# Reciprocal roots of the norms on GpSimd, between the weight transfers, in an eight-core decoder layer

### Which function is being tuned?

```
def rms_norm(x, gain):
    xf = x.astype(jnp.float32)
    y = xf * lax.rsqrt(jnp.mean(xf * xf, axis=-1, keepdims=True) + RMS_EPS)
    return (y * gain.astype(jnp.float32)).astype(x.dtype)

h = h + 0.5 * swiglu(rms_norm(h, g_ffn1), w_ffn1_in, w_ffn1_out)
u = rms_norm(h, g_mix);  proj = u @ w_mix_in              # q, k, v, gates, conv input
mixed = concatenate([rms_norm(attn, g_attn_out), rms_norm(conv, g_conv_out)])
h = h + mixed @ w_mix_out
h = h + memory_cross_attention(rms_norm(h, g_xattn), rms_norm(mem, g_mem), w_xq, w_xkv, w_xo)
h = h + 0.5 * swiglu(rms_norm(h, g_ffn2), w_ffn2_in, w_ffn2_out)
return rms_norm(h, g_final)
```

### What was edited?

The 12 VectorE instructions of each "newton" and "newtonM" step are gone. In their place stand two GpSimd instructions on the same small tile: `tensor_scalar` (mean plus epsilon) and `tensor_tensor` with the operation `pow` against a constant tile `mhalf` of -0.5. They count on a new semaphore, `pool_norm`. GpSimd's program now walks the slots too: ahead of the roots of slot k it issues every weight load with `gone` below k. SBUF addresses are rounded to 32 bytes where they were rounded to 64, to make room for `mhalf`; the order and the waits of the loads among themselves stay the same.

```
@@ dve_program
-        def newton(key, f, n, nfeat, after, *names):
-            ...
-                if kind == "newton":
-                    ...
-                    newton(nk, sm[i], n_width(nk), D, [("ss", nk, c) for c in range(n_width(nk))], ("root", nk))
-                elif kind == "newtonM":
-                    ...
+        e.memset(mhalf[:, :], -0.5).then_inc(*dve_const.tick(("mhalf",)))
@@ pool_program
-        for gone, begun, key, landed, under in tile_loads():
+        def root(key, f, n, nfeat, after, *names):
+            for s in seen.need(*after, ("mhalf",)):
+                e.wait_ge(*s)
+            e.tensor_scalar(out=f[:, 1, 0:n], in0=f[:, 0, 0:n], scalar1=1.0 / nfeat, scalar2=RMS_EPS,
+                            op0=ALU.mult, op1=ALU.add).then_inc(*pool_norm.tick(("mean", key)))
+            for s in seen.need(("mean", key)):
+                e.wait_ge(*s)
+            e.tensor_tensor(out=f[:, 2, 0:n], in0=f[:, 1, 0:n], in1=mhalf[:, 0:n], op=ALU.pow).then_inc(
+                *pool_norm.tick(*names))
+
+        def load(key, landed, under):
             for s in seen.need(*[("tileread", k) for k in under]):
                 e.wait_ge(*s)
             t = views[key]
             e.dma_start(out=t[:, :, :], in_=tile_src(key).rearrange("p (k n) -> p k n", n=t.shape[2])).then_inc(
                 *landed.tick(("tile", key)))
+
+        loads = tile_loads()
+        for k in range(NS):
+            while loads and loads[0][0] < k:
+                load(*loads.pop(0)[2:])
+            for step in steps[k]:
+                kind, a = step[0], step[1:]
+                if kind == "newton":
+                    nk, = a
+                    root(nk, sm[r_sm.of(nk)], n_width(nk), D, [("ss", nk, c) for c in range(n_width(nk))], ("root", nk))
+                elif kind == "newtonM":
+                    H, part = a
+                    root(("M", H, part), mx[2 * (H % 2) + part], 4, 512,
+                         [("ssc", H, 3)] if part else [("ssa", H, blk) for blk in range(4)], ("rootM", H, part))
+        for t in loads:
+            load(*t[2:])
```

More of the change, by code:

```diff
@@ L398, in build_program @@
     top = [16512]
-    SB_END = 229376
+    SB_END = 229344
     def at(name, shape, dt, addr):
@@ L404, in room @@
     def room(nbytes):
-        addr = (top[0] + 63) // 64 * 64
+        unit = 32
+        addr = (top[0] + unit - 1) // unit * unit
         top[0] = addr + nbytes
@@ L456, in build_program @@
     sinkb = sb("sinkb", [128, 8], BF16)
+    mhalf = sb("mhalf", [128, 4], F32)
     sm = [sb(f"sm{i}", [128, 4, 4], F32) for i in range(6)]
@@ L469, in build_program @@
     tf_addr = room(tf_size)
-    tm_addr = (top[0] + 63) // 64 * 64
-    tm_size = (SB_END - tm_addr) // 64 * 64
+    tm_addr = (top[0] + 31) // 32 * 32
+    tm_size = (SB_END - tm_addr) // 32 * 32
     assert tm_size >= 10240, tm_size
@@ L517, in build_program @@
     dve_conv = sig("dve_conv_step")
+    pool_norm = sig("pool_norm_step")
     dve_soft = sig("dve_softmax_step")
@@ L521, in build_program @@
              pe_full, act_gate, act_norm, act_out, act_prob, act_tab, dve_const, dve_ffn, dve_norm, dve_rope,
-             dve_conv, dve_soft, dve_out]
+             pool_norm, dve_conv, dve_soft, dve_out]
     B = Banks()
@@ L1308, in dve_program @@
                 kind, a = step[0], step[1:]
-                if kind == "newton":
-                    nk, = a
-                    i = r_sm.of(nk)
-                    newton(nk, sm[i], n_width(nk), D, [("ss", nk, c) for c in range(n_width(nk))], ("root", nk))
-                elif kind == "xn":
+                if kind == "xn":
                     scale(*a)
```

### What did one profiled run look like?

One profiled execution on the slowest core, in us unless ns is written; L12 is line 12 of the kernel. 1 busy time (PEld: TensorE's weight loads), 2 busy tenths in 40 slices (PEclk: granted clock), 3 DMA queues, 4 the chain that ended last, 5 costly groups with the idle time before them and its releaser, 6 DMA issues.

```text
span 3201.0 us, 47931 instructions; the slowest of 8 cores (3165.6 to 3201.0 us)
## 1 busy us (share of the span) xinstructions
PE 2860.4 (89%) x15556; PEld 1415.5 (44%) x15854; DVE 1726.8 (54%) x3940; ACT 948.6 (30%) x1968; POOL 248.4 (8%) x471
## 2 busy tenths in 40 slices
PE   3899698989889998899989999899988999989996
PEld 2545344534444444344544445444454445445442
DVE  4354366456546554665446645575545655654534
ACT  3202233233323142342323323332323332432111
POOL 0100000000000000000000010000000000000000
PEclk9999899999999999999999999999999999999998
DMA  6644746565395455565577455574557547443652
GB/s 150 109 93 70 192 73 135 102 123 99 66 236 96 98 99 129 147 149 109 85 178 170 96 98 123 139 169 98 99 116 188 129 70 161 89 89 87 168 91 71
DMA packets 111698, 383.30 MB, mean 120 GB/s; under 512 B 13408, under 2 KB 15072, under 8 KB 111456
## 3 DMA queue, kind: packets, MB, share of 16 engines
q0 software_dynamic: 67248, 230.95, 43.3%
q1 hardware_dynamic: 44208, 149.26, 13.4%
HBM read 559.04 MB, written 52.04 MB: 191 GB/s over the span
## 4 chain that ended last, share of the span: by engine, by line
PE 68%; DVE 14%; issue 8%; DMA 6%; ACT 3%; DVEq 1%; SPq 0%; ACTq 0%; POOL 0%; POOLq 0%
PE ps L630 63%; DVE xn L1161 4%; DMA xst<-h 2%; ACT junk L949 1%; DMA hM<-h 1%; DVE sg L1104 1%; DVE sm L1143 1%; DVE sm L1147 1%; PE ps L765 1%; DVE sm L1150 1%; PE ps L673 1%; PE ps L780 1%; DMA xst<-x 1%; ACT pT L1006 1%; DVE hF L1170 1%
## 5 line engine op out<-in xcount | busy, mean ns | idle before, releaser
L630 PE MATMUL ps<-uF,wt 128*128 128x512 bf16 x5474 | 1279.4, 383 | 44.4 <-DVE sg L1104 34.0
L630 PEld LDWEIGHTS ps<-uF,wt 128*128 128x128 bf16 x5632 | 550.8, 99 | 682.9 <-issue 71.7
L630 PE MATMUL ps<-wt,act 128*128 128x512 bf16 x2739 | 632.1, 385 | 4.9 <-issue 1.1
L928 ACT ACTIVATE sg<-ps 128x512 f32<-128x512 f32 (+1 forms) x374 | 216.2, 578 | 1076.8 <-PE ps L630 1010.0
L630 PEld LDWEIGHTS ps<-wt,act 128*128 128x128 bf16 x2816 | 277.7, 99 | 327.7 <-issue 20.7
L630 PE MATMUL ps<-uM,wt 128*128 128x512 bf16 x1551 | 369.1, 381 | 14.4 <-ACT pT L1006 6.7
L1104 DVE SCALAR_TENSOR_TENSOR sg<-sg,ps 128x512 f32<-128x512 f32 (+1 forms) x374 | 246.8, 660 | 242.3 <-ACT sg L928 240.9
L1119 DVE SCALAR_TENSOR_TENSOR hF<-ps,hF 128x512 f32<-128x512 f32 x256 | 176.9, 691 | 346.5 <-PE ps L630 332.2
L1112 DVE TENSOR_TENSOR act<-sg,ps 128x512 bf16<-128x512 f32 x352 | 242.2, 688 | 151.7 <-PE ps L630 133.3
L673 PE MATMUL ps<-cbf,xn 128*128 128x128 bf16 x1056 | 96.9, 247 | 208.2 <-DVE xn L1161 199.9
L630 PEld LDWEIGHTS ps<-uM,wt 128*128 128x128 bf16 x1600 | 149.8, 98 | 180.4 <-issue 16.8
(11 more groups left out here) (153 smaller groups left out, 2190.7 us busy)
## 6 DMA issues: line engine op xcount, KB each, us to landing
wt<-w_ffn_in POOLq DMA_DIRECT2D x176, 512.0 KB, 7.5
wt<-w_ffn_out POOLq DMA_DIRECT2D x64, 512.0 KB, 6.3
hF<-x SPq DMA_DIRECT2D x32, 512.0 KB, 12.3
h<-hF SPq DMA_DIRECT2D x32, 512.0 KB, 12.8
hM<-h SPq DMA_DIRECT2D x32, 512.0 KB, 11.1
wt<-w_cx POOLq DMA_DIRECT2D x32, 512.0 KB, 6.0
wt<-w_mo POOLq DMA_DIRECT2D x32, 512.0 KB, 5.9
wt<-w_xq POOLq DMA_DIRECT2D x32, 512.0 KB, 6.3
```

The costliest lines, as they stand in the source:

```text
L630: m = e.matmul(out, lhsT=a, rhs=b, start=i == 0, stop=i == len(pairs) - 1)
L928: e.activation(out=t[:, 0:n], in_=ps[:, B.of(unit), 0:n], func=AF.Tanh, scale=0.5).then_inc(*act_gate.tick(("sg", unit)))
```

### How fast was the old version?

| what | us |
|---|---|
| median of 3 runs | 3205.85 |
| lowest and highest run | 3199.62, 3219.25 |
| span of the profiled execution, slowest core (0) | 3201.0 |
| spans of the eight cores in it | 3165.6 to 3201.0 |
| TensorE busy | 2860.4 (89%) |
| VectorE busy | 1726.8 (54%) |
| ScalarE busy | 948.6 (30%) |
| GpSimd busy | 248.4 (8%) |

### Faster or slower?

Change in run time: -4.9%.

In some executions of either kernel the cores of one die or of both run at a lower granted clock and take longer; ratios and times here leave these out (three of the six of the changed kernel, whose median over all six is 3115.84 us). The changed kernel took 3046.38, 3055.93 and 3056.84 us, the kernel before 3199.62 us and up: a ratio of 0.9509, with a 95% interval of 0.9469 to 0.955. On the 3205.85 us of before that is 3048 us, where 3050 was forecast. The profiled execution has a span of 3044.8 us on its slowest core, core 1; the eight spans are 3012.1 to 3044.8.

What follows compares the result with a forecast made beforehand. TensorE bounds the kernel, about 60% of its idle time being one wait on root, scaling, transpose. Savings 63 + 11 + 22 + 10 + 12 + 23 + 14 = 155 us from 3201.0 gave 3046, by the median 3051, forecast 3050 (range 3005 to 3090).

Steps and rivals of the forecast that it cites:

- The root, L = 1.1 us: On GpSimd, from the sum's arrival to the root: 1.1 us, range 0.5 to 3, where Newton took 3.2.
- 30 long waits x 2.1 = 63, and 11 for early ones: TensorE's waits over 2.1 us before first transposes: each saves 2.1; some ten, with sums there early, save 1.1 more.
- the wait moves to the loads of blocks: Rival: late norms wait for loads of xst or hM instead, leaving a gain of 64 us, time 3142; chance 0.08.
- 25 short waits, 22 us, and the second ones, 10 us: Before transposes: shorter waits of first groups end wholly, 22 us; a third of the pairs' second groups' waits goes, 10.
- Other waits on VectorE, 23 us: TensorE's three smaller waits on VectorE, 45.7 us together, from its backlog, much of it Newton's: half goes, 23 us.
- The clock, 14 us: Mean granted clock rises from 0.970 to 0.975 with shorter TensorE pauses, saving 14 us of 2860.
- its throughput is not the price: VectorE, busy 54% of the span: a root counts only where TensorE, or the end, waits behind it.
- The tail, 12 us: After the last addition, eight scalings run without four roots between them: 13 us, of which 12 taken.
- The queue, nothing: GpSimd's queue of roots and loads: delay of loads behind roots costed at nothing, covered by distance to first use.
- The port, up to 18 us: If GpSimd cannot read SBUF during a scaling, 16 second norms of pairs save less: at most 18 us longer.
- The slower rival: Root on GpSimd too long: break-even at L = 4.6 us, 58 us slower (3264) by L = 6; chance 0.05.
- VectorE's busy time, 195 us less: Sign in the changed kernel's profile: VectorE has 1188 instructions fewer and some 195 us less busy time.

Runs made afterwards that it cites:

- busy_after: Changed kernel plus 12 idle VectorE multiplications behind the second scaling of each input norm, roots staying on GpSimd; ratio 0.9728 to the kernel before.
- busy_before: Changed kernel plus 12 idle VectorE multiplications where the Newton steps stood (79 norms), without waiting for the sum; ratio 0.9831 to the kernel before.
- root_5pow: Changed kernel with four more powers in each GpSimd root, each waiting for the one before; ratio 0.9858 to the kernel before.
- layer_newton: Changed kernel with the 83 roots on sm back on VectorE in 12 steps each, the 16 on mx staying on GpSimd; ratio 0.9996 to the kernel before.
- tail_newton: Changed kernel with only the last job's four final-norm roots back on VectorE in 12 steps each; ratio 0.9554 to the kernel before.
- roots_first: Changed kernel with GpSimd issuing each load one slot later than it could be asked for; ratio 0.949 to the kernel before.

### Why was the forecast right, and where its steps were not?

- **The time**, 3050 us against 3048, is closer than its terms, and by luck: the waits of the transposes were put 30 us too high (106 against 75.5), the other waits 8 and the clock 22 too low, and these cancel. The split of the mechanism was wrong too: the forecast hung most of the gain on the shorter chain and little on VectorE's freed time.
- **The root, L = 1.1 us**: 1.2 measured (1.36 from sum to scaling). The mean was put at 0.2 and is 0.19, the power at 0.6 and is 0.71.
- **30 long waits x 2.1 = 63, and 11 for early ones**: this failed. Twenty of the waits gave 47.2 us, 2.36 each, so the price was right; the other ten gave nothing, which the prediction had as a rival ("the wait moves to the loads of blocks") and not as a share of the sum. It takes 27 of the 74 us. For six of the ten the loads are shown above.
- **25 short waits, 22 us, and the second ones, 10 us**: 16.6 and 9.2 (22.7 to 6.1, 29.6 to 20.4).
- **Other waits on VectorE, 23 us**: 31. **The clock, 14 us**: TensorE's busy time fell by 36; a rise of the granted clock by 0.010 makes 29 of 2877 by the prediction's own rule, and the other 7 were not traced. These two were undersized, and the reason is the sentence "its throughput is not the price". busy_after shows 70 us for VectorE's time with no root made longer. The clock goes with TensorE's rests, if roughly: 0.981 with 135.6 us before the transposes, 0.971 with 177.2 in busy_before, 0.968 with 216.5 in root_5pow, but 0.961 with 206.9 in layer_newton. The prediction took the clock's share from the shorter waits of the transposes alone and had not counted on the other waits.
- **The tail, 12 us**: 11.8, and 11.6 in tail_newton.
- **The queue, nothing**: held: roots_first gains nothing that can be measured, and the one wait for a weight is 3.8 us where it was 3.6.
- **The port, up to 18 us**: 16 root instructions are stretched, by 9.8 us in all (last section). How much of that is on the path no run shows.
- **The slower rival**: the power is 0.71 us, over twice the 0.3 us estimated beside this rival and far from its 3.5. Its break-even of 4.6 us was too low: root_5pow is still faster than the kernel before.
- **VectorE's busy time, 195 us less**: 183.8. The idle time before the transposes was to fall to near 100 us and stayed at 135.6.

### What carries over to other kernels?

When a chain of small instructions leaves an engine, price two things apart: the chain's length where someone waits for its result, and the time that the engine gets back for whoever waits for its other work. Here the second was the larger (70 us against 42, each with some 20 us to either side), on an engine that was 54% busy. And before crediting a late step with its saving, ask what released its input: where a buffer's turn (load, sum, root, scaling, next load) is already longer than the work beside it, the saving can go back to the transfer.

### What did the runs show of the hardware?

A power on GpSimd takes 0.71 us for 128x2 and 1.03 for 128x4, the mean plus epsilon 0.19 for both; a step of VectorE on the same tile takes 0.16. So the simple instruction is 1.2 times as long there, the power 4.4 times, and it still replaces twelve.

GpSimd's instructions can be stretched when a scaling runs. Its timeline in the changed kernel, and VectorE's beside it:

```profile
896.18 0.19 POOL L1425 TENSOR_SCALAR sm<-sm 128x2 f32<-128x2 f32 x1 [22.42 <-ACT junk L952]
...
899.53 1.07 POOL L1425 TENSOR_SCALAR sm<-sm 128x2 f32<-128x2 f32 x1 [2.29 <-ACT junk L952]
900.74 0.69 POOL L1429 TENSOR_TENSOR sm<-sm,mhalf 128x2 f32<-128x2 f32 x1
```

```profile
898.07 2.47 DVE L1135 SCALAR_TENSOR_TENSOR xn<-hM,sm,gM 128x1024 bf16<-128x1024 f32 x2
```

The mean that takes 0.19 us elsewhere took 1.07 and ended at 900.60, just after the pair of scalings (900.54). Of GpSimd's 198 root instructions 16 are stretched, each under a VectorE instruction on two SBUF tensors or, three times, one on `pb`; the scalings keep their 1.27 to 1.29 us. The Trainium skill, "SBUF — State Buffer", section "SBUF: two separate sides", describes this as an exclusive lock on a shared port pair; the trace agrees, on GpSimd's side, with one point that I had wrong: the instruction waits for the scaling that runs, and can be served between two that stand back to back, as the last root of the program is (3033.31, 1.55 us, with eight scalings from 3030.64 to 3040.28). On VectorE's side no delay is seen: four scalings began 18 to 49 ns after a mean of 0.19 us on GpSimd and took 1.28 to 1.29 us. Together the stretching is 9.8 us of GpSimd's time; how much of it lies on the path was not measured.
